# Two attention biases of a hybrid decoder layer: the sample's from a table of rows, the prompt's in one fp32r product

### What does this kernel compute?

```python
# log f = log_sigmoid(f_logit + b_f), cum[t] = sum_{j<=t} log f[j]
def _fox_softmax(s, cum_q, cum_k, mask):
    bias = jnp.swapaxes(cum_q, 1, 2)[..., :, None] - jnp.swapaxes(cum_k, 1, 2)[..., None, :]
    logits = s.astype(jnp.float32) * ATTN_SCALE + bias.astype(jnp.float32)
    logits = jnp.where(mask, logits, -jnp.inf)
    return jax.nn.softmax(logits, axis=-1)
...
# prompt: q, k of 256 rows, keys up to the query's own row
# samples: keys are the 256 cached rows and the 4 new ones
cum_all = jnp.cumsum(jnp.concatenate([f_past.astype(jnp.float32), logf], axis=1), axis=1)
o = _sample_attention(q, k, v, cum_all[:, P:], cum_all, k_past, v_past)
```

### What was edited?

The sample's bias becomes a table `bias_s` of 128 partitions (one row for each query of each head) by eight samples by 288 keys. Each column of the page sums is copied to the rows that need it before the transpose, so that the transpose gives the table's rows; the sums and masks of the new keys come from one small product. VectorE adds the table in the pass that takes the maximum and writes the sum to `s_s`, which ScalarE then reads in place of PSUM. The prompt's `ncum` becomes fp32r: partitions 0 to 15 hold the rounded part and 64 to 79 the rest, and one product with a two-part selector `pick` adds both.

```diff
         upto = place("upto", [P, TP], where=R + 3 * DA * 4)
         after = place("after", [P, P], where=R + 3 * DA * 4 + TP * 4)
 
-        suf = place("suf", [P, SB, NPG, H], where=R + 3 * DA * 4 + (TP + P) * 4)
+        suf = [place(f"suf{j}", [P, SB * NPG // 2, CT, 2, 4 * ST], where=x)
+               for j, x in ((0, R + 3 * DA * 4 + (TP + P) * 4), (1, tail))]
+        assert 3 * DA * 4 + (TP + P) * 4 + SB * NPG * P * 2 <= 2 * B_ACT8 and tail + SB * NPG * P * 2 <= top
         w = R + 2 * B_ACT8
-        cumk = place("cumk", [32 + ST, SB, KEYS], where=w); w += SB * KEYS * 4
+        bias_s = place("bias_s", [P, SB, KEYS], where=w); w += SB * KEYS * 4
         q_bd = place("q_bd", [P, CT, 80], where=w); w += CT * 80 * 4
-        ncum = place("ncum", [DH + H, 3 * P], where=w); w += 3 * P * 4
+        ncum = place("ncum", [DH + H, 3 * P], F32R, where=w); w += 3 * P * 4
+        pick = place("pick", [DH + H, H], F32R, where=w); w += H * 4
+        newk = place("newk", [32 + ST, TS], where=w); w += TS * 4
         assert w <= o_qkv, (w, o_qkv)
 
         w = off_split
...
         f_ps, f_z, f_ln, f_lf, lfr_ps, lfr_done, cum_ps, cum_done = (sem(n) for n in (
             "f_ps", "f_z", "f_ln", "f_lf", "lfr_ps", "lfr_done", "cum_ps", "cum_done"))
         s_zout = sem("zout_done")
-        fixed, cleared, pool_sel, sums_ready = (sem(n) for n in ("fixed", "cleared", "pool_sel", "sums_ready"))
+        fixed, newk_ready, pool_sel, sums_ready = (sem(n) for n in ("fixed", "newk_ready", "pool_sel", "sums_ready"))
         z_ready, z_ps, z_out = sem("z_ready"), sem("z_ps"), sem("z_out")
         z_made, y_made = sem("z_made"), sem("y_made")
         rowT_ps, rowT_a, rowT_d, suf_ps, suf_done, sufT_ps, sufT_done = (sem(n) for n in (
...
                 pe.wait_ge(sums_ready, 1)
                 pe.wait_ge(lfr_done, 1)
                 pe.wait_ge(s_lfc, 16 * SB * NPG)
+                pe.wait_ge(newk_ready, 1)
+                pe.wait_ge(pool_sel, 1)
                 pages = lfc[:, :, :, :]
                 acc = bank[7][:, 0:SB * NPG * H].rearrange("p (s g h) -> p s g h", s=SB, g=NPG)
                 pe.matmul(acc, after[:, :], pages, start=True, stop=False)
-                pe.matmul(acc[:, :, 0, :], ones[:, 0:P], pages[:, :, 1, :], start=False, stop=True).then_inc(suf_ps, 1)
-                for p0 in (0, DH):
-                    acc = bank[6][p0:p0 + H, :]
-                    pe.matmul(acc[:, 0:TP], lfr[:, 0, :], upto[:, :], start=True, stop=False, tile_position=(0, p0))
-                    mm = pe.matmul(acc[:, P:TP], lfr[:, 1, :], upto[:, 0:P], start=False, stop=True,
-                                   tile_position=(0, p0))
-                mm.then_inc(cum_ps, 1)
+                pe.matmul(acc[:, :, 0, :], ones[:, 0:P], pages[:, :, 1, :], start=False, stop=True)
+                pe.matmul(bank[7][:, PAST:KEYS], selq[:, :, :], newk[:, :], start=True, stop=True).then_inc(suf_ps, 1)
+                acc = bank[6][0:H, :]
+                pe.matmul(acc[:, 0:TP], lfr[:, 0, :], upto[:, :], start=True, stop=False)
+                pe.matmul(acc[:, P:TP], lfr[:, 1, :], upto[:, 0:P], start=False, stop=True).then_inc(cum_ps, 1)
 
             def turn_suf():
                 pe.wait_ge(suf_done, 1)
...
                 for s in range(SB):
                     for pg in range(NPG):
                         c0 = (s % 2) * PAST + pg * P
-                        mm = pe.transpose(bank[4 + s // 2][0:H, c0:c0 + P], suf[:, s, pg, :], ident[:, :])
+                        rows = suf[s // 4][:, NPG * (s % 4) + pg, :, :, :].rearrange("p c x y -> p (c x y)")
+                        mm = pe.transpose(bank[4 + s // 2][:, c0:c0 + P], rows, ident[:, :])
                 mm.then_inc(sufT_ps, 1)
 
             def turn_rows(n):
...
                 if s > 0:
                     pe.wait_ge(S_max, 2 * s)
                 for j in range(2):
-                    r0 = DH * j
-                    pick = ident[r0:r0 + H, r0 + 2 * s + j:r0 + 2 * s + j + 1].broadcast_to([H, P])
-                    pe.matmul(bank[j][:, 0:3 * P], pick, ncum[r0:r0 + H, :], start=True, stop=False,
-                              tile_position=(r0, 0), skip_group_check=True)
+                    h = 2 * s + j
+                    pe.matmul(bank[j][:, 0:3 * P], pick[:, h:h + 1].broadcast_to([DH + H, P]), ncum[:, :],
+                              start=True, stop=False, skip_group_check=True)
                 for j in range(2):
                     rows = slice(DH * j, DH * j + DH)
                     pe.matmul(bank[j][:, 0:P], qT[rows, s, 0:P], kT[rows, s, 0:P], start=False, stop=True,
...
                 pe.wait_ge(sK_new, min(s, 1) + 1)
                 pe.wait_ge(sQ, s + 1)
                 if s > 0:
-                    pe.wait_ge(sS_exp, s)
+                    pe.wait_ge(sS_max, s)
                 if s > 1:
                     pe.wait_ge(sO_lo, s - 1)
-                for c in range(CT):
-                    pe.matmul(bank[6][32 * c:32 * c + 32, 0:KEYS], selq[:, c, :], cumk[:, s, :], start=True, stop=False,
-                              tile_position=(0, 32 * c))
                 for r in range(2):
                     for c in range(CT):
                         mm = pe.matmul(bank[6][32 * c:32 * c + 32, 0:KEYS], q_bd[:, c, 32 * r:32 * r + 32],
-                                       KTs[j][:, 2 * c + r, :], start=False, stop=r == 1, tile_position=(0, 32 * c))
+                                       KTs[j][:, 2 * c + r, :], start=r == 0, stop=r == 1, tile_position=(0, 32 * c))
                 mm.then_inc(sS_ps, 1)
 
             def turn_s(s):
...
                     return
                 pe.wait_ge(sO_sb, s + 1)
                 if s + 1 < SB:
-                    pe.wait_ge(sS_exp, s + 2)
+                    pe.wait_ge(sS_max, s + 2)
                 else:
                     pe.wait_ge(sO_lo, s)
                 pe.transpose(bank[6][:, 0:P], o_s[:, 0:P], ident[:, :])
...
                     act.wait_ge(sufT_ps, 1)
                     act.wait_ge(fixed, 1)
                     for b in range(4):
-                        ins = nc.scalar.copy(cumk[0:H, 2 * b:2 * b + 2, 0:PAST],
-                                             bank[4 + b][0:H, :].rearrange("p (s n) -> p s n", s=2))
+                        ins = nc.scalar.copy(bias_s[:, 2 * b:2 * b + 2, 0:PAST],
+                                             bank[4 + b][:, :].rearrange("p (s n) -> p s n", s=2))
                     ins.then_inc(sufT_done, 1)
                 if u == 22:
                     copy_row(act, nc.scalar.copy, 2)
...
 
             def exp_sample(s):
                 act.wait_ge(sS_max, s + 1)
-                if s > 0:
-                    act.wait_ge(sP_ps, s)
-                nc.scalar.activation(s_s[:, :], bank[6][:, 0:KEYS], ACT.Exp, bias=small[:, 8:9],
+                nc.scalar.activation(s_s[:, :], s_s[:, :], ACT.Exp, bias=small[:, 8:9],
                                      accum_out=small[:, 9:10]).then_inc(sS_exp, 1)
 
             def copy_pT_s(s):
...
 
             def copy_sums():
                 dve.wait_ge(suf_ps, 1)
-                nc.vector.tensor_copy(suf[:, :, :, :], bank[7][:, 0:SB * NPG * H].rearrange(
-                    "p (s g h) -> p s g h", s=SB, g=NPG)).then_inc(suf_done, 1)
+                dve.wait_ge(sums_ready, 1)
+                n = SB * NPG * H // 2
+                for j in range(2):
+                    rows = suf[j][:, :, :, 0, :].rearrange("p s c (q t) -> p (s c) q t", t=ST)
+                    src = bank[7][:, n * j:n * j + n].rearrange("p (s q) -> p s q", q=4)
+                    ins = nc.vector.tensor_copy(rows, src.unsqueeze(3).broadcast_to([P, n // 4, 4, ST]))
+                ins.then_inc(suf_done, 1)
                 dve.wait_ge(cum_ps, 1)
-                for p0 in (0, DH):
-                    own.mark(ts(ncum[p0:p0 + H, 0:P], bank[6][p0:p0 + H, 0:P], -1.0, None, ALU.mult))
-                    own.mark(ts(ncum[p0:p0 + H, P:3 * P], bank[6][p0:p0 + H, 0:TP], -1.0, None, ALU.mult))
-                dve.wait_ge(fixed, 1)
+                own.mark(nc.vector.memset(ncum[:, :].bitcast(F32), 0.0))
+                own.mark(nc.vector.tensor_copy(pick[:, :], ident[0:DH + H, 0:H]))
+                own.wait()
+                own.mark(nc.vector.tensor_copy(pick[DH:DH + H, :], ident[DH:DH + H, DH:DH + H]))
+                for c0, c1 in ((0, 0), (P, 0), (TP, P)):
+                    own.mark(ts(ncum[0:H, c0:c0 + P], bank[6][0:H, c1:c1 + P], -1.0, None, ALU.mult))
+                own.wait()
+                for c0, c1 in ((0, 0), (P, 0), (TP, P)):
+                    own.mark(stt(ncum[DH:DH + H, c0:c0 + P], bank[6][0:H, c1:c1 + P], -1.0,
+                                 ncum[0:H, c0:c0 + P].bitcast(F32), ALU.mult, ALU.subtract))
                 for s in range(SB):
-                    at_ = slice(ST * s, ST * s + ST)
-                    own.mark(ts(cumk[0:H, s, PAST + ST * s:PAST + ST * s + ST], cq[:, at_], -1.0, None, ALU.mult))
```

(26 more changed lines are left out.)

### What does the profiler show before the change?

How to read it: one execution, slowest core, us unless ns; L and a number is a source line. 1 busy time by engine, 2 the same in 40 slices (tenths; PEclk the granted TensorE clock), 3 DMA queues, 4 the chain that set the end, 5 groups by cost and what they waited for, 6 DMA issues and landing times.

```text
span 1828.9 us, 32073 instructions
## 1 busy us (share of the span) xinstructions
PE 1802.0 (99%) x13775; PEld 1683.2 (92%) x13775; DVE 881.1 (48%) x1065; ACT 708.2 (39%) x829; POOL 25.5 (1%) x77
## 2 busy tenths in 40 slices
PE   8999999999999999999999999999999999999997
PEld 6788988897599999998969999999999999999996
DVE  3556753234644343453465334344443445566565
ACT  4333223334643333343364323333333334545453
POOL 0001000010000000000000000000000000000000
PEclk9999999999999999999999999999999999999999
DMA  9997879865564445549837464444444444444541
GB/s 321 361 358 264 298 292 332 305 251 190 210 228 162 163 167 166 171 165 348 320 134 256 166 225 169 169 165 161 161 161 165 168 166 167 162 161 162 163 159 53
DMA packets 193881, 382.40 MB, mean 209 GB/s; under 512 B 8981, under 2 KB 17645, under 8 KB 193487
## 3 DMA queue, kind: packets, MB, share of 16 engines
q1 hardware_dynamic: 190032, 378.04, 59.2%
q0 software_dynamic: 1328, 2.58, 0.4%
q10 hardware_dynamic: 2424, 0.37, 0.2%
HBM read 376.15 MB, written 4.81 MB: 208 GB/s over the span
## 4 chain that ended last, share of the span: by engine, by line
PE 94%; DVE 2%; DMA 1%; ACT 1%; issue 1%; SPq 0%; DVEq 0%; ACTq 0%
PE bank L615 29%; PE bank L617 28%; PE bank L616 28%; PE bank L625 4%; PE bank L853 1%; DMA x_rows<-in_x_sample 1%; PE bank L987 1%; DMA ada<-in_w_ada 1%; PE bank L634 1%; PE bank L672 0%; PE bank L956 0%; DVE xT L2163 0%; PE bank L906 0%; PE bank L923 0%; PE bank L832 0%
## 5 line engine op out<-in xcount | busy, mean ns | idle before, releaser
L615 PE MATMUL bank<-a_lo,w_hi 128*128 128x288 f32 x3648 | 1085.7, 298 | 6.7 <-DVE a_lo L1750 3.3
L616 PE MATMUL bank<-a_hi,w_hi 128*128 128x288 f32 x3648 | 1076.9, 295 | 0.0
L617 PE MATMUL bank<-a_hi,w_lo 128*128 128x288 f32 x3648 | 1073.1, 294 | 0.0
L1609 DVE TENSOR_TENSOR w_lo<-raw,w_hi 128x2048 fp32r<-128x2048 f32 x240 | 550.1, 2292 | 709.5 <-ACT w_hi L1156 708.9
L1156 ACT CAST w_hi<-raw 128x2048 fp32r<-128x2048 f32 x239 | 456.0, 1908 | 867.2 <-PE bank L617 819.8
L615 PEld LDWEIGHTS bank<-a_lo,w_hi 128*128 128x128 f32 x3648 | 684.2, 188 | 25.7 <-issue 19.4
L617 PEld LDWEIGHTS bank<-a_hi,w_lo 128*128 128x128 f32 x3648 | 687.6, 188 | 0.0
L616 PEld LDWEIGHTS bank<-a_hi,w_hi 128*128 128x128 f32 x3648 | 685.6, 188 | 0.0
L1709 DVE TENSOR_TENSOR a_lo<-hid,a_hi 128x1152 fp32r<-128x1152 f32 x44 | 59.4, 1352 | 12.3 <-ACT a_hi L1186 12.3
L625 PE MATMUL bank<-ada,cT 128*32 128x512 f32 (+1 forms) x608 | 63.0, 551 | 0.5 <-DMA ada<-in_w_ada 0.5
L1186 ACT CAST a_hi<-hid 128x1152 fp32r<-128x1152 f32 x44 | 50.8, 1156 | 0.0
(11 more groups left out here) (293 smaller groups left out, 949.1 us busy)
## 6 DMA issues: line engine op xcount, KB each, us to landing
raw<-in_w_ffn_in SPq DMA_DIRECT2D x88, 1024.0 KB, 4.9
raw<-in_w_in SPq DMA_DIRECT2D x76, 1024.0 KB, 9.0
ada<-in_w_ada SPq DMA_DIRECT2D x60, 1024.0 KB, 9.5
raw<-in_w_ffn_out SPq DMA_DIRECT2D x44, 1024.0 KB, 5.1
ada_o<-in_w_ada SPq DMA_DIRECT2D x26, 1024.0 KB, 9.6
raw<-in_w_o SPq DMA_DIRECT2D x16, 1024.0 KB, 5.5
ada<-in_w_ada SPq DMA_DIRECT2D x16, 512.0 KB, 9.7
raw<-in_cache_k SPq DMA_DIRECT2D x16, 512.0 KB, 4.6
```

The source lines that it names most:

```text
L615: pe.matmul(acc, w_hi[buf][:, a, cols], lo[:, kt, :], start=first and a == 0, stop=False)
L616: pe.matmul(acc, w_hi[buf][:, a, cols], hi[:, kt, :], start=False, stop=False)
L617: mm = pe.matmul(acc, w_lo[buf][:, a, cols], hi[:, kt, :], start=False, stop=last and a == tiles - 1)
L1609: tt(w_lo[buf][:, :, :], raw[s][:, :, :], w_hi[buf][:, :, :].bitcast(F32), ALU.subtract).then_inc(raw_turn, 1)
```

### How fast was the old version?

| | |
|---|---|
| median of 3 runs | 1828.35 us (1828.08 to 1828.42) |
| the profiled execution's own time | 1830.57 us |
| its span in the trace | 1828.9 us |
| TensorE (PE) busy | 1802.0 us, 99% of the span |
| VectorE (DVE) busy | 881.1 us, 48% |
| ScalarE (ACT) busy | 708.2 us, 39% |
| chain that ended last, by engine | PE 94%, DVE 2%, DMA 1%, ACT 1%, issue 1% |
| steps 1 to 7 of the attention loop | 441.51 to 503.93 us |

### Did it help?

Run time stayed within half a per cent, down by 0.2%.

| | before | after |
|---|---|---|
| median of 11 runs each | 1828.84 us (1828.08 to 1837.24) | 1825.72 us (1824.10 to 1832.58) |
| the profiled execution's time, its span | 1830.57 us, 1828.9 us | 1824.64 us, 1823.0 us |
| TensorE busy, matmuls | 1802.0 us, 13775 | 1794.4 us, 13693 |

The ratio of the times is 0.998 with an interval of 0.9971 to 0.9988: the kernel is 2.2 to 5.3 us faster. The forecast was 1822.4 us, 6.0 us less; the median of the change lies 3.3 us above it and 0.5 us above its range.

What follows compares the result with a forecast made beforehand. TensorE was taken to bound the sample loop; 6 x 0.62 + 7 x 0.48 = 7.1 us saved, less some 0.9 us for VectorE's tables and 0.2 us for tight waits, net 6.0 us: 1822.4 us, range 1820.2 to 1825.2.

Steps and rivals of the forecast that it cites:

- TensorE bounds the loop, and the sample's bias products go off it: In the sample loop, 9.36 us a step of TensorE work; 0.62 us per sample leaves, counted for six samples.
- The pair as two fp32r products takes 0.36 us: The prompt's bias products over 384 columns: 0.18 us each, 0.36 a pair for 0.84, 0.48 saved in seven pairs.
- Steps 6 and 7 keep nothing: Loop's end, ScalarE's queue: step 6 loses its 1.1 us, step 7 nearly all of 0.62 us.
- VectorE's longer list gives back 0.9 us: Ahead of the page sums' transposes: VectorE's table work grows about 2.1 us, so TensorE waits some 0.9 us.
- tight waits ahead of the loop 0.2 us: Before the sample loop: tight waits may take 0.2 us more.
- The strongest rival: Prompt pair: fp32r no faster than fp32, overlap lost, 1.68 us a pair, 1831.4 us; slower had chance 0.04.

### Why was the prediction right in direction and main mechanism, and off in some sizes?

The main cause of the gain is that TensorE, which worked end to end through the attention loop, lost 0.62 us of bias products per sample: with the sample's table alone the kernel took 1825.03 us (0.9983 of before), and the stretch of its trace from the seventh weight product, at about 92 us, to the merge behind attention was 3.7 us shorter (407.5 us for 411.2). The prompt's fp32r product alone took 1.8 us off that stretch, and both together 5.4 us.

- *TensorE bounds the loop, and the sample's bias products go off it.* Right for steps 1 to 5: a step fell from 9.36 to 8.44 us, of which 0.62 us is the sample's. Step 0 went from 9.15 to 8.36 us, 0.79 us of the 1.10 that its sample and pair make; that is taken up below. VectorE's pass with the table takes 0.46 us, as the pass for the maximum alone did (and 0.08 us to read its accumulator), and stays off the chain of waits inside the loop.
- *The pair as two fp32r products takes 0.36 us.* This is the step that failed. It took 0.36 us ahead of the loop and 0.54 us inside it, so five steps gained 0.30 us each and not 0.48: 0.9 us too much in the sum. With each product issued twice the four took 0.90 us in the loop and 0.70 us ahead of it: 0.18 us per product as estimated from the weight products, and 0.18 us more, once, after the sample's score products. The timeline of after shows where: ahead of the loop the pair's weight loads start 0.12 us before its first matmul, inside it with the matmul, behind 0.47 us without a weight load. The load ahead of the loop:

```profile
430.64 0.32 PEld L910 LDWEIGHTS bank<-ncum,pick 80*128 80x128 f32 x2
```

  The load in step 1:

```profile
441.53 0.30 PEld L910 LDWEIGHTS bank<-ncum,pick 80*128 80x128 f32 x2 [0.47 <-issue]
```

  The Trainium skill (TensorE: Matmul & The Clock Gate, section "What happens when you issue a matmul") says that weight loads are pulled ahead of running matmuls where the row groups do not conflict or the load goes to the background weight buffer. The first line agrees, 0.12 us ahead, and the second shows a place where it did not happen. Whether the exposed load is all of the 0.18 us, or the change from the 32-column products to full-width ones costs something by itself, was not tried.
- *Steps 6 and 7 keep nothing.* Right in kind, too large: of about 1.54 us (two samples' 0.62 and a pair's 0.30) they kept about 0.45. From the prompt's value products just ahead of step 6 (at 486.96 us before, 481.40 after) to the merge it took 16.97 us before and 16.52 us after. ScalarE's wait for the weight tile holds most of the rest: with the same cast fed from data that had long landed, the stretch was 0.9 us shorter. The Trainium skill (the same page, the line on queue depths in "Architectural detail") calls ScalarE a strict first-in, first-out engine; the trace agrees: the copy of `o_s` started at 487.81 us, at the cast's end, though its input was ready about a microsecond sooner.
- *VectorE's longer list gives back 0.9 us, tight waits ahead of the loop 0.2 us.* The sum, 1.1 us, was met by luck: 1.2 us were given back, but otherwise. VectorE's list grew by 1.7 us where 2.1 was reckoned (401.08 to 404.19 us before, 400.46 to 405.30 after), and the wait at the transposes of the page sums cost 0.56 us (the turn, which is the weight product that they lie in, went from 8.14 to 8.70 us, and back to 8.14 when 0.64 us of constants were made earlier). The small product for the new keys, which the prediction put at nothing, lengthened the turn before from 8.83 to 9.15 us, 0.32 us. The other 0.3 us went in step 0, where TensorE waits for ScalarE's copy of `v_rows` and then for VectorE's part of the prompt's softmax, two waits that before does not have. The timeline of after:

```profile
434.67 0.33 PEld L837 LDWEIGHTS bank<-ident,vT 128*32 128x32 f32 x4 [0.26 <-ACT v_rows L406]
...
437.80 0.31 PEld L927 LDWEIGHTS bank<-ident,s_p 128*128 128x128 f32 x3 [0.19 <-DVE s_p L2031]
```

- *The strongest rival,* an fp32r product no faster than fp32 and so a pair of 1.68 us, did not come: the pair took 0.54 us.
- *1822.4 us.* The forecast's terms give 6.0 us and the traces 5.4, partly by errors that cancel: 0.9 us too much for the pairs, 0.45 too little for steps 6 and 7. The medians differ by only 3.1 us, and that of the change lies 0.5 us above the range. The other 2.3 us do not lie in that stretch of the two traces, and here the cause is argued rather than shown. In the trace of after the clock falls to half during the sixth weight product, which takes 8.0 us; in four other traces it does not, and the product takes 6.5 us. By their mean clock about half of the runs of before were free of the fall (13 of 25), and one of eleven of the change, so the medians may differ by its 1.5 us; that one run took 1824.10 us, 4.3 less than the median of those 13. The remaining 0.8 us is within the spread of the start-up, as the sixth product starts anywhere from 83.45 to 86.62 us. No trace tells, either, how much longer attention is when the weight tile lands late: its DMA took 5.04 to 5.64 us in the traces in which it was waited for. The prediction set its sum against the best runs of before as if this were the same in both. The change alone does not bring the fall: in a later batch 9 of 10 runs of before had a mean clock below 0.998, and only 5 of 11 of two kernels that hold the change. What decides whether it comes stays open.

### What carries over to other kernels?

Where one engine works end to end, work moved off it was gained in full in the repetitions that waited for nothing else (0.92 us in each of the steps 1 to 4), and not in those tied to something from elsewhere: look there for a wait that is nearly there already (0.15 us before, 1.02 us after, for a copy behind a DMA's arrival). A product's cost is to be read beside the products that it will follow: the same pair cost 0.36 us in one place and 0.54 us in another. Against an effect of 0.3%, compare stretches of traces from one marker to another rather than spans or medians, since here 1.5 us of clock came and went, and the start-up differed by 1.9 us between two traces of one kernel.

### What did the runs show of the hardware?

- An fp32r product over 384 columns with 80 rows took 0.18 us, two fp32 products over 384 columns in two row groups of 16 rows 0.84 us together; behind narrow (32-column) fp32 products the fp32r pair paid 0.18 us more, once.
- A VectorE copy from PSUM that spreads each value over four columns (128x512 out) took 0.68 us (1.28 us for two in the chain, which overlap), no more than the 0.69 us of a plain 128x512 copy.
- The granted clock fell to 1.2 GHz for 3.4 us during the sixth weight product in four of eight traces, and stayed at 2.4 GHz in the other four. In the trace of after TensorE had been idle for 2.35 us just ahead of that product; the trace with the sample's table alone, which has no fall, shows the same 2.35 us.
